# The delta-rule scan: one fp32 state update with a copy to bf16, and the scores' product ahead of the next step

## The diff under test

In a slot `pe_o` (the product of scores and `v_new` of the step before) now comes ahead of `pe_y` (the next step's products). VectorE no longer computes the state from PSUM once into `Sb` and once into `Sf`: it computes `Sf`, waits for that, and copies the live directions of `Sf` into `Sb` with one instruction.

```diff
--- before.py
+++ after.py
@@ -719,10 +719,10 @@
                 pe.wait_ge(*tok.at(0, b))
             pe.wait_ge(*rrow.at(0))
             for sl in plan:
+                if sl["o"]:
+                    pe_o(pe, *sl["o"])
                 if sl["y"]:
                     pe_y(pe, *sl["y"])
-                if sl["o"]:
-                    pe_o(pe, *sl["o"])
                 for N, h, g, k in sl["live"]:
                     pe_first(pe, N, h, g, k)
                 pe_between(pe, sl["h"], sl["rel"], 0)
@@ -1707,8 +1707,7 @@
                         dve_merge(dve, N, g, 1)
                         dve_keys(dve, N)
                 if sl["y"] and sl["y"][1] < NST - 1:
-                    dve_state(dve, *sl["y"], Sb, Sb_ok)
-                    dve_state(dve, *sl["y"], Sf, Sf_ok)
+                    dve_state(dve, *sl["y"])
                 for N, h, g, k in sl["live"]:
                     if 3 <= k <= 8:
                         dve_merge(dve, N, g, k - 1)
@@ -1756,7 +1755,7 @@
                 dve.wait_ge(*kpp_ok.at(N - 2))
             dve.tensor_copy(fl(ktg[:, N % 2]), bank16(N % 4)[:, 0:256]).then_inc(*ktg_ok.up(N))
 
-        def dve_state(dve, h, i, to, done):
+        def dve_state(dve, h, i):
 
             S = NST * h + i
             dve.wait_ge(*kvp.at(S))
@@ -1768,10 +1767,13 @@
                 d = a["d"]
                 kv = banks[5][:, d * 128:(d + 1) * 128]
                 if i == 0:
-                    m = dve.tensor_copy(to[S % 2][:, d, :], kv)
+                    m = dve.tensor_copy(Sf[S % 2][:, d, :], kv)
                 else:
-                    m = dve.scalar_tensor_tensor(to[S % 2][:, d, :], Sf[(S - 1) % 2][:, d, :], eGl[:, d * 4 + h, a["c"]:a["c"] + 1], kv, ALU.mult, ALU.add)
-            m.then_inc(*done.up(S))
+                    m = dve.scalar_tensor_tensor(Sf[S % 2][:, d, :], Sf[(S - 1) % 2][:, d, :], eGl[:, d * 4 + h, a["c"]:a["c"] + 1], kv, ALU.mult, ALU.add)
+            m.then_inc(*Sf_ok.up(S))
+            dve.wait_ge(*Sf_ok.at(S))
+            live = [a["d"] for a in steps[i] if not a["last"]]
+            dve.tensor_copy(fl(Sb[S % 2][:])[:, min(live) * 128:(max(live) + 1) * 128], fl(Sf[S % 2][:])[:, min(live) * 128:(max(live) + 1) * 128]).then_inc(*Sb_ok.up(S))
 
         def dve_o(dve, h, i):
             S = NST * h + i
```

## The program it belongs to

```python
def step(S, xs):
    u_c, w_c, q_c, qk_c, k_c, gl = xs
    v_new = u_c - jnp.einsum('bhck,bhkv->bhcv', w_c, S)
    o = jnp.einsum('bhck,bhkv->bhcv', q_c, S) + jnp.einsum('bhij,bhjv->bhiv', qk_c, v_new)
    S = gl * S + jnp.einsum('bhck,bhcv->bhkv', k_c, v_new)
    return S, o
_, o = lax.scan(step, S0, (u, w, q_dec, qk, k_dec, g_last))
```

## Baseline

| what | value |
|---|---|
| time, median of 3 runs | 2054.46 us (2052.05 to 2056.33) |
| profiled execution, time and span | 2062.55 us, 2061.0 us |
| span of the cores | 2038.6 to 2061.0 us |
| TensorE busy | 1717.6 us (83%) |
| VectorE busy | 1013.8 us (49%) |
| ScalarE busy | 882.5 us (43%) |
| GpSimd busy | 586.2 us (28%) |
| chain that ended last, by engine | PE 66%, DVE 9%, issue 8%, DMA 7%, ACT 5% |

### One profiled run, no edit

How to read it: one execution, slowest core, us unless ns; L and a number is a source line. 1 busy time by engine, 2 the same in 40 slices (tenths; PEclk the granted TensorE clock), 3 DMA queues, 4 the chain that set the end, 5 groups by cost and what they waited for, 6 DMA issues and landing times.

```text
span 2061.0 us, 44314 instructions; the slowest of 8 cores (2038.6 to 2061.0 us)
## 1 busy us (share of the span) xinstructions
PE 1717.6 (83%) x14174; PEld 1067.9 (52%) x14174; DVE 1013.8 (49%) x2653; ACT 882.5 (43%) x2265; POOL 586.2 (28%) x796
## 2 busy tenths in 40 slices
PE   6449888888888888888888488598678899999998
PEld 2335456555655556555566277486533344444443
DVE  0531456665667565665556446747745323222212
ACT  2734354555555554454434524614634224233211
POOL 0012233143322422222212256656612102112020
PEclk9559999999999899988999599899889999999999
DMA  9640100100010000001232131112179949789391
GB/s 272 216 73 6 11 2 7 12 7 2 7 12 2 7 2 2 7 21 64 88 111 71 16 51 22 21 51 73 22 143 202 195 113 114 125 126 133 75 136 41
DMA packets 157164, 137.21 MB, mean 67 GB/s; under 512 B 22800, under 2 KB 140304, under 8 KB 156944
## 3 DMA queue, kind: packets, MB, share of 16 engines
q0 software_dynamic: 119296, 55.68, 22.9%
q1 hardware_dynamic: 37648, 78.70, 11.7%
HBM read 181.65 MB, written 8.39 MB: 92 GB/s over the span
## 4 chain that ended last, share of the span: by engine, by line
PE 66%; DVE 9%; issue 8%; DMA 7%; ACT 5%; POOL 1%; DVEq 1%; SPq 1%; ACTq 0%; POOLq 0%
PE bank L78 64%; DMA wst<-w_fi 4%; PE bank L81 2%; DMA xt<-xs 2%; DVE yT L109 1%; DMA yT<-ada_w 1%; DVE Sf L103 1%; DVE rts L93 1%; ACT L84 1%; DVE Sb L103 1%; ACT Xs L87 1%; ACT yT L87 1%; DVE rst L106 1%; DMA rwk<-w_in 1%; POOL qtok L93 1%
## 5 line engine op out<-in xcount | busy, mean ns | idle before, releaser
L109 DVE CAST_PREDICATED yT<-lm,bank 128x256 bf16<-128x256 uint8 (+1 forms) x728 | 271.7, 408 | 191.3 <-PE bank L78 131.5
L87 ACT CAST Xs<-bank 128x256 bf16<-128x256 f32 x624 | 211.3, 383 | 59.2 <-PE bank L78 57.6
L78 PE MATMUL bank<-yT,wst 128*128 128x512 bf16 x928 | 209.2, 385 | 12.5 <-DMA wst<-w_fi 12.5
L93 POOL TENSOR_TENSOR Ks<-ktg,neG 128x256 bf16<-128x256 bf16 x104 | 63.7, 612 | 489.5 <-DVE ktg L90 427.5
L78 PE MATMUL bank<-hT,wqk 128*128 128x512 bf16 (+2 forms) x736 | 195.2, 381 | 1.5 <-ACT Lrow L87 1.5
L93 DVE TENSOR_TENSOR aT<-bank,sg 128x512 bf16<-128x512 f32 x88 | 60.8, 691 | 230.8 <-PE bank L78 196.5
L78 PE MATMUL bank<-yT,Mn 128*128 128x128 bf16 x1248 | 153.2, 229 | 22.2 <-DVE yT L109 9.1
L87 ACT CAST yT<-bank 128x256 bf16<-128x256 f32 (+2 forms) x188 | 86.3, 459 | 186.6 <-PE bank L78 185.7
L78 PE MATMUL bank<-yT,Xs 128*128 128x64 bf16 x1248 | 134.9, 198 | 29.4 <-ACT Xs L87 27.3
L78 PEld LDWEIGHTS bank<-yT,wst 128*128 128x128 bf16 x928 | 91.1, 99 | 124.8 <-issue 21.1
L84 ACT ACTIVATE sg<-bank 128x512 bf16<-128x512 f32 x88 | 52.5, 597 | 232.5 <-PE bank L78 232.3
(11 more groups left out here) (253 smaller groups left out, 3577.2 us busy)
## 6 DMA issues: line engine op xcount, KB each, us to landing
wst<-w_fi POOLq DMA_DIRECT2D x58, 512.0 KB, 9.5
xt<-xs SPq DMA_DIRECT2D x34, 512.0 KB, 6.3
hT<-w_fi POOLq DMA_DIRECT2D x60, 256.0 KB, 7.7
ob<-w_fo SPq DMA_DIRECT2D x22, 512.0 KB, 8.3
kT<-ada_w SPq DMA_DIRECT2D x8, 1024.0 KB, 5.3
vtok<-ada_w SPq DMA_DIRECT2D x8, 1024.0 KB, 5.4
out<-ob SPq DMA_DIRECT2D x16, 512.0 KB, 2.7
x<-xo SPq DMA_DIRECT2D x12, 512.0 KB, 5.6
```

Of the source, the lines that this page charges most:

```text
L78: return self.real.matmul(out, lhsT, rhs, start=start, stop=stop) if self.real else Nothing()
L87: return self.real.copy(out, in_) if self.real else Nothing()
L93: return self.real.tensor_tensor(out, a, b, op) if self.real else Nothing()
L109: return self.real.copy_predicated(out, mask, data) if self.real else Nothing()
```

## Expected

TensorE was taken as the scan's busiest engine, with VectorE's arrival at the merges deciding: -9 us and +3 to +6 us, perhaps half counted, gave about -2 us from 2054, so 2052 us, range 2042 to 2063.

## Timing with the edit

The kernel now needs 0.69% more time.

The kernel after takes 2070.61 us (median of 3 runs, 2069.86 to 2072.11) against 2054.46 us: a ratio of 1.0069, 95% interval 1.0048 to 1.0090. Some executions ran with a lower granted clock on one die or both and took over 2100 us; they stand in no comparison here. The prediction of 2052 us and its range up to 2063 us were wrong, and so was the direction.

The account below looks back on a forecast made before the run.

Parts of the forecast that it names:

- the price of the copy: VectorE's new copy of the state to bf16 in the scan: at most 282 ns with two directions, about 0.2 us with one.
- half of everything on the path: VectorE reaching the merges (-9 us two-direction steps, +3 to +6 us single-direction): perhaps half counts, about -2 us.
- a shorter wait for the fp32 state comes back as a wait for a merge: TensorE in the scan: most of a shorter fp32-state wait returns as waiting for merges behind the state on VectorE; no size.
- the only time that the change can touch directly: TensorE's waits for the states in the scan: 24.4 us for fp32 and 11.9 us for bf16, 72 waits in all.
- a gain from the order on TensorE: Scores' product ahead of the next step's products on TensorE: may add a little to the gain, no size given.
- The stated way to the other side: Adjacent-slot steps reading the new bf16 state: 0.3 us later on 62 steps, about 2067 us; slower had chance 0.27.

## Review

### Why the prediction was wrong

The change replaced the second computation of the scan's state from PSUM by a copy of the fp32 state in SBUF to bf16, and let TensorE make the product of a step's scores and `v_new` ahead of the next step's products. It made the kernel 0.69% slower (2070.61 against 2054.46 us).

**The main cause: the copy runs into GpSimd's key products and is held up.** In about every second step with a single direction (30 of 64 on core 3) VectorE's update and copy come right behind its copy of new keys that GpSimd is waiting for, so GpSimd's multiplication by them has mostly been running for 0.15 us when the copy of the state starts. That copy then takes up to 0.54 us in place of 0.23 us, and the merges (VectorE's predicated copies into the triangular inverses) behind it come late for TensorE, whose wait for them rose from 11.1 to 44.5 us. The single-direction stretches of the scan became 15 us longer on core 3, and 12 us of that are time in which TensorE stood idle. With GpSimd's key products held back until the copy was done, and nothing else changed, the kernel took 1.0016 times as long as before in place of 1.0069, which gives back about 11 of the 14 us (6 to 16 us by the two intervals). The same hold in the kernel before gave 0.9992 (0.9982 to 1.0002), so by itself it is worth 4 us at most.

The page "SBUF — State Buffer" of the Trainium skill, section "Who interferes with whom", says that VectorE shares a pair of SBUF ports with GpSimd, that a VectorE copy or cast can run in a mode that needs this pair when its operands meet certain conditions, and that whichever comes second is then blocked. It also says that an instruction with at most one SBUF input outside those modes doesn't contend with GpSimd. The traces agree on both counts: the copy took 0.23 us alone and up to 0.54 us under GpSimd's product, and in all 30 cases ended 0.08 us after that product, while the update that it replaced, with one operand from PSUM, took 0.34 us with GpSimd's product running beside it. In which mode the copy ran no trace shows.

**The step that failed first: the price of the copy.** The prediction took "at most the 282 ns of the 128x256 copy" and about 0.2 us for a single direction, and put the collision with GpSimd at nothing without a reason. The copy that it took the price from read PSUM, and the new one reads and writes SBUF. Alone the new one costs about what was said (0.23 and 0.29 us); the averages in the scan of core 3 are 0.37 and 0.35 us. So VectorE reached the merges of a single-direction step not 0.05 to 0.1 us later but 0.23 us on average (0.76 us from the start of the state to the next instruction, against 0.53 us, core 3): 64 x 0.23 = 15 us. With GpSimd held back it was 0.11 us, close to what was predicted.

**The step that failed second: half of everything on the path.** The prediction let half of the gain of the two-direction steps and half of the loss of the single-direction ones count. Measured, VectorE came 0.06 us sooner on average in the 64 two-direction steps (0.98 against 1.04 us; 0.14 us had been predicted), but their stretches took 589.1 us against 589.8 us, almost nothing. In the single-direction stretches the whole 15 us of delay arrived: 264.1 against 248.6 us. Half of a gain of 4 us and of a loss of 15 us would have been about 6 us; the kernel lost 14. Why the one counts whole and the other hardly at all is argued and not shown: with both directions TensorE has more products of its own between a state and the merges.

**Right in kind, but not in size: a shorter wait for the fp32 state comes back as a wait for a merge.** TensorE's waits for the two states fell by 12 us in all (36.3 to 24.3 us) and those for merges rose by 33 us. In the stretches with both directions the waits for states fell from 15.4 to 7.4 us and those for merges rose from 8.6 to 22.1 us, and the stretches took as long as before. With a single direction 20.1 became 15.5 us and 0.8 became 20.7 us, and the stretches took 15 us longer. That the 36.3 us were "the only time that the change can touch directly" was therefore too narrow a bound: the waits for merges were 11.1 us before and could grow.

**Not seen: a gain from the order on TensorE.** The prediction said that the earlier product may add a little. It added nothing that the runs can tell from zero: with the old order and the copy the ratio was 1.0078 (1.0062 to 1.0094), as with the whole change, and the new order alone, without the copy, gave 2055.43 and 2057.12 us beside 2053.0 to 2058.91 us.

**The stated way to the other side was not the one that came.** It was the bf16 state, 0.3 us later, holding up the steps that read it at once (about 2067 us; the 6 us that this sum takes off have no source in it). This came near the measured 2070.61 us by luck: TensorE waited 4.2 us for that state after, against 11.9 us before, and the time went to the merges. The earlier product hides part of that wait, since TensorE now waits for the fp32 state first; with the old order and the copy TensorE did wait 26.4 us for the bf16 state, yet the kernel was no slower than the whole change within the intervals.

What is left when the collision is gone is 0.16% (about 3 us). On core 3 the single-direction stretches are then still 6 us longer than before (254.6 against 248.6 us) and the rest of the scan some 3 us shorter. The merges of such a step start 0.64 us after the state on average in place of 0.53 us, because the copy has to wait for the update where two updates overlapped; 64 times that difference is some 7 us. No run took that part away by itself, so it is argued from the rows, and the later bf16 state may have a part in it.

### What to carry to other kernels

Before trading a computation from PSUM for a copy within SBUF on VectorE, look at what GpSimd runs at that moment: the price of the copy is not its own 0.23 us but that of the GpSimd instruction it may have to sit out. Where the plan is fixed, the collision is fixed with it, and here it came in about every second step; one more wait that moves GpSimd's instruction behind the copy took about three quarters of the loss away. And count saved VectorE time only in the stretch where the engine is on the path: here 10 us less VectorE work went with a kernel that is 14 us slower.

### What the runs showed of the hardware beyond that

The copy of 128 columns took longer on average than that of 256 (360 and 351 ns on core 0), because it met GpSimd earlier in the product: on core 3 0.16 us into it on average, while 21 of the 32 wide copies that met GpSimd came 0.43 us in.

A copy that was held up didn't need its whole own time after the end of the GpSimd instruction. The narrow one, 0.23 us alone, ended 0.08 us after it, and the wide one, 0.29 us alone, about 0.15 us after it. So some 0.14 us of either copy had passed under the wait, by these records.
